# Turning q, k and the normalised attention output with DMA instead of TensorE in an eight-core decoder layer

### Which function is being tuned?

```python
q = rotary(q.reshape(B, L, N_HEADS, DK), pos)
k = rotary(k.reshape(B, L, N_HEADS, DK), pos) * (DK ** -0.5)
def step(R, inp):                       # chunks of 128 tokens
    qc, kc, vc = inp
    s = jnp.einsum('bhid,bhjd->bhij', qc, kc) * dmask[None]
    o = jnp.einsum('bhij,bhjv->bhiv', s, vc) + \
        jnp.einsum('bhid,bhdv->bhiv', qc, R) * xi[None, :, :, None]
    R = R * g_c[None, :, None, None] + \
        jnp.einsum('bhjd,bhjv->bhdv', kc * zeta[None, :, :, None], vc)
    return R, o
...
o = ((o - mu) * lax.rsqrt(var + EPS)).reshape(B, L, D_V) * gn_gain
r = (jax.nn.silu(g_ret) * o).astype(x.dtype)
m = jax.nn.sigmoid(g_a) * a + jax.nn.sigmoid(g_r) * r
x1 = x + rmsnorm(jnp.einsum('bld,de->ble', m, w_out), g_post_mix)
```

### Which lines change?

76 transposing DMAs, issued by SP, write `qkT` (40, one for each step and pair) and the columns of `mT` (36, all tiles but the context's, which TensorE goes on turning). TensorE's turns and ScalarE's copies of these go. SP walks the same list of steps as the other engines, so that its state loads and stores stand between the transposes. The rows of `mT` grow from 1154 to 1168 columns with the data at column 14; `vS` moves to another place, and its copy waits for the last product of the pair before. The turns of tiles 8 and 9 stand earlier in the list of the tail, and ten semaphores of `h2T` become two.

```diff
-    tail = {2: [("tr", 9)], 3: [("sc", 9)], 4: [("ot", 8), ("o", 9), ("z", 9)], 6: [("ot", 9)]}
+    tail = {2: [("tr", 9)], 3: [("sc", 9), ("ot", 8)], 4: [("o", 9), ("z", 9), ("ot", 9)]}
...
-        mT = V("mT", 36928, BF16, "p (k n) -> p k n", k=16)
+        mT = V("mT", 37376, BF16, "p (k n) -> p k n", k=16)[:, :, 14:1168]
...
# TensorE
-                    elif step == "tr":
-                        w.wait_ge(v_rot, (hp, n))
-                        claim(6, 7)
-                        pv = PH(6).bitcast(BF16).rearrange("p (h n) -> p h n", h=4)
-                        for h in range(4):
-                            ins = e.transpose(out=pv[:, h, :], in_=qk[n % 2][:, h, :], identity=identb)
-                        ins.then_inc(p_att.h, p_att.up(("tr", hp, n)))
-                        release((6, 7), (a_T, ("tr", hp, n)))
                     elif step == "sc":
-                        w.wait_ge(a_T, ("tr", hp, n))
+                        w.wait_ge(d_qT[n % 2], (hp, n))
...
-                    elif step == "ot":
+                    elif step == "ot" and ti == CTX:
...
# ScalarE
+                if n == 3:
+                    w.wait_ge(p_att, ("ot", hp, 1))
+                elif n > 3:
+                    w.wait_ge(d_oT[n % 2], (hp, n - 2))
+                elif hp > 0:
+                    w.wait_ge(d_oT[turn_of(n)], (hp - 1, (0, 9, 8)[n]))
...
                     if step == "vb":
                         w.wait_ge(p_v, (hp, n))
+                        if hp > 0:
+                            w.wait_ge(v_m, ("m", hp - 1, 3))
...
-                        w.wait_ge(p_att, ("tr", hp, n))
-                        e.copy(out=qkT[n % 2], in_=PH(6).bitcast(BF16).rearrange("p (h n) -> p h n", h=4)).then_inc(
-                            a_T.h, a_T.up(("tr", hp, n)))
...
# SP
+                for step, n in HP_STEPS:
+                    if step == "qk":
+                        w.wait_ge(v_rot, (hp, n))
+                        if n == 2:
+                            w.wait_ge(v_st, ("qTm", hp))
+                            w.wait_ge(v_st, ("S", hp, 0))
+                        elif n > 2:
+                            w.wait_ge(p_att, ("o", hp, n - 2))
+                        elif hp > 0:
+                            w.wait_ge(p_att, ("o", hp - 1, 8 + n))
+                        e.dma_start_transpose(out=qkT[n % 2], in_=qk[n % 2].rearrange("p h d -> p (h d)")).then_inc(
+                            d_qT[n % 2].h, d_qT[n % 2].up((hp, n), 16))
+                    elif step == "ot" and LOOP[n] != CTX:
+                        w.wait_ge(a_gn, (hp, n))
+                        c0, c1 = cols_of(LOOP[n])
+                        e.dma_start_transpose(out=mT[:, 4 * hp:4 * hp + 4, c0:c1],
+                                              in_=onS if n == 0 else on[n % 2]).then_inc(
+                            d_oT[turn_of(n)].h, d_oT[turn_of(n)].up((hp, n), 16))
...
+                    elif step == "seq":
+                        s = n
+                        w.wait_ge(v_st, ("Rs", hp, s))
+                        e.dma_start(out=nr_s[s, 2 * hp:2 * hp + 2].rearrange("h d v -> d h v"), in_=Rs[s % 4]).then_inc(
+                            d_sto[s % 4].h, d_sto[s % 4].up((hp, s), 16))
+                        if s >= 1 and s + 3 < 16:
+                            load_state(hp, s + 3)
```

More of the change, by code:

```diff
@@ L154, with turn_of @@
                [[0], [1], [2], [3], [4], [5], [6], [7], [8]]]
-def ot_bank(n):
-    return 4 if n == 0 else 3 if n >= 8 else 2
+def turn_of(n):
+    return 2 if n == 0 else n % 2
 def down_slot(i):
@@ L218, in place @@
             return o
-        B_HT, B_MT, B_MISC, B_W, B_F, TOTAL = 0, 40960, 77888, 143936, 209472, 212800
+        B_HT, B_MT, B_MISC, B_W, B_F, TOTAL = 0, 40960, 78336, 143936, 209472, 212800
         place(B_HT, B_MT, ("hT", 40960))
-        place(B_MT, B_MISC, ("mT", 36928))
+        place(B_MT, B_MISC, ("mT", 37376))
         place(B_F, TOTAL, ("tab", 2080), ("identb", 256), ("stat", 512), ("gns", 256))
@@ L230, in build_program @@
         place(A["htok"], B_W, ("mask0", 2048), ("mask1", 2048), ("u", 5120), ("zT", 4640), ("Rf", 2048), ("Rbf", 1024),
[1 row of a table removed]
[1 row of a table added]
               ("STm0", 512), ("STm1", 512), ("kpp0", 512), ("kpp1", 512), ("kS", 512), ("on0", 1024), ("on1", 1024),
               ("uo", 1024), ("bands", 2560), ("wpool", 2048), ("qTm", 8192), ("st", 8192), ("Rb", 4096),
-              ("kppm", 1024), ("spare", 544))
+              ("kppm", 1024), ("vS", 1024), ("spare", 544))
         place(A["st"], B_W, ("sret", 4 * NF), ("sr", 4 * NF), ("sa", 4 * NF))
@@ L288, in build_program @@
         d_wo = [S("d_wo%d" % i) for i in range(16)]
-        d_h2 = [S("d_h2%d" % i) for i in range(10)]
+        d_h2 = [S("d_h2%d" % i) for i in range(2)]
+        d_qT = [S("d_qT%d" % i) for i in range(2)]
+        d_oT = [S("d_oT%d" % i) for i in range(3)]
         d_gf = S("d_gf")
@@ L303, in build_program @@
                   d_np, d_sc0, d_sc, d_nc, d_misc, d_gb] + d_x + d_ht + d_wk[0] + d_wk[1] + d_qk + d_v + d_g + d_mask + d_st + d_sto
-                 + d_wo + d_h2 + [d_gf] + d_bx + d_x1 + d_ut + d_up + d_dn + d_fg + d_fx + d_dx + d_y)
+                 + d_wo + d_h2 + d_qT + d_oT + [d_gf] + d_bx + d_x1 + d_ut + d_up + d_dn + d_fg + d_fx + d_dx + d_y)
         hT = V("hT", 40960, BF16, "p (k n) -> p k n", k=16)
         hT0 = V("hT0", 28672, BF16, "p (k n) -> p k n", k=16)
-        mT = V("mT", 36928, BF16, "p (k n) -> p k n", k=16)
-        Mw = [V("mT", 8192, BF16, "p (k n) -> p k n", boff=9232 * i, k=16) for i in range(4)]
-        Mall = V("mT", 36928, BF16, "p (q n) -> p q n", q=4)
+        mT = V("mT", 37376, BF16, "p (k n) -> p k n", k=16)[:, :, 14:1168]
+        Mw = [V("mT", 8192, BF16, "p (k n) -> p k n", boff=9344 * i, k=16) for i in range(4)]
+        Mall = V("mT", 37376, BF16, "p (q n) -> p q n", q=4)
         h2T = V("hT", 37376, BF16, "p (k n) -> p k n", k=16)[:, :, 14:1168]
@@ L567, in tensor_program @@
                         release((6, 7), (a_z, (hp, n)))
-                    elif step == "ot":
+                    elif step == "ot" and ti == CTX:
                         w.wait_ge(a_gn, (hp, n))
[L570 to L573, removed]
+                        claim(4, 5)
+                        src = on[1]
+                        pv = PH(4).bitcast(BF16)
                         for c in range(4):
@@ L577, in tensor_program @@
                         ins.then_inc(p_att.h, p_att.up(("ot", hp, n)))
-                        release((2 * ob, 2 * ob + 1), (a_T, ("ot", hp, n)))
+                        release((4, 5), (a_T, ("ot", hp, n)))
                     elif step == "sv":
@@ L671, in tensor_program @@
                 for t in range(3 * c + 1, 3 * c + 4):
-                    w.wait_ge(d_h2[t], "all")
+                    w.wait_ge(d_h2[t % 2], t)
                 claim(2 * bank, 2 * bank + 1)
@@ L813, in scalar_program @@
                                ).then_inc(a_z.h, a_z.up((hp, n)))
-                    elif step == "ot":
+                    elif step == "ot" and ti == CTX:
                         w.wait_ge(p_att, ("ot", hp, n))
-                        c0, c1 = cols_of(ti)
-                        pv = PH(2 * ot_bank(n)).bitcast(BF16).rearrange("p (c n) -> p c n", c=4)
-                        e.copy(out=mT[:, 4 * hp:4 * hp + 4, c0:c1], in_=pv[:, :, 128 - (c1 - c0):128]).then_inc(
+                        pv = PH(4).bitcast(BF16).rearrange("p (c n) -> p c n", c=4)
+                        e.copy(out=mT[:, 4 * hp:4 * hp + 4, 0:2], in_=pv[:, :, 126:128]).then_inc(
                             a_T.h, a_T.up(("ot", hp, n)))
@@ L832, in scalar_program @@
                             w.wait_ge(v_st, ("Rs", hp, 15))
+                            w.wait_ge(d_oT[2], (hp, 0))
                             w.wait_own(a_gn)
@@ L853, in scalar_program @@
                 if t > 2:
-                    w.wait_ge(d_h2[t - 2], "all")
+                    w.wait_ge(d_h2[t % 2], t - 2)
                 w.wait_own(a_b)
@@ L1054, in vector_program @@
                             w.wait_ge(a_kpp, (hp, n - 2))
+                            w.wait_ge(d_qT[n % 2], (hp, n - 2))
+                        elif hp > 0:
+                            w.wait_ge(a_kpp, (hp - 1, 8 + n))
+                            w.wait_ge(d_qT[n % 2], (hp - 1, 8 + n))
                         e.tensor_tensor(out=qk[n % 2], in0=t1, in1=t2, op=ALU.add).then_inc(
@@ L1069, in vector_program @@
                     elif step == "tr" and n == 0:
-                        w.wait_ge(a_T, ("tr", hp, 0))
+                        w.wait_ge(d_qT[0], (hp, 0))
                         w.wait_ge(v_st, "zero")
@@ L1120, in vector_program @@
                         ch = 4 * hp + n
-                        w.wait_ge(a_T, ("ot", hp, 9))
+                        w.wait_ge(a_T, ("ot", hp, 1))
+                        for t in (0, 8, 9):
```

(23 more changed lines are left out.)

### What did one profiled run look like?

One profiled execution on the slowest core, in us unless ns is written; L12 is line 12 of the kernel. 1 busy time (PEld: TensorE's weight loads), 2 busy tenths in 40 slices (PEclk: granted clock), 3 DMA queues, 4 the chain that ended last, 5 costly groups with the idle time before them and its releaser, 6 DMA issues.

```text
span 2194.7 us, 33785 instructions; the slowest of 8 cores (2189.3 to 2194.7 us)
## 1 busy us (share of the span) xinstructions
PE 2128.8 (97%) x12672; PEld 1201.9 (55%) x12672; DVE 925.0 (42%) x1689; ACT 815.2 (37%) x1678; POOL 106.4 (5%) x204
## 2 busy tenths in 40 slices
PE   5699999999999999999999999999999999999998
PEld 3356565666665565664445666666666665444443
DVE  4555533453355335432555545454545453000023
ACT  2563531443145215521335555555555553000010
POOL 1000010001000100010000000000000001001000
PEclk9899999999999999999999999999999999999999
DMA  9747382539252834386666333333333335937289
GB/s 157 175 134 152 93 143 32 134 92 150 34 133 74 145 54 126 79 140 129 189 192 128 74 63 73 65 71 66 70 66 69 68 68 103 184 77 132 52 223 303
DMA packets 101516, 247.54 MB, mean 113 GB/s; under 512 B 26334, under 2 KB 64346, under 8 KB 87386
## 3 DMA queue, kind: packets, MB, share of 16 engines
q0 software_dynamic: 28800, 133.95, 36.3%
q1 hardware_dynamic: 69964, 101.99, 15.4%
q10 hardware_dynamic: 2592, 9.44, 1.2%
HBM read 328.68 MB, written 46.35 MB: 171 GB/s over the span
## 4 chain that ended last, share of the span: by engine, by line
PE 90%; DMA 5%; ACT 2%; issue 1%; DVE 1%; POOL 0%; DVEq 0%; ACTq 0%; SPq 0%; POOLq 0%
PE ps L675 31%; PE ps L613 17%; PE ps L691 16%; PE ps L654 6%; PE ps L485 6%; PE ps L476 5%; PE ps L494 3%; DMA arena<-xall 2%; DMA arena<-xs 2%; PE ps L459 1%; PE ps L627 1%; PE ps L504 1%; PE ps L514 1%; PE ps L592 1%; PE ps L598 1%
## 5 line engine op out<-in xcount | busy, mean ns | idle before, releaser
L675 PE MATMUL ps<-arena 128*128 128x384 bf16 (+1 forms) x4224 | 687.9, 326 | 1.2 <-DMA arena<-arena 1.2
L675 PEld LDWEIGHTS ps<-arena 128*128 128x128 bf16 x4224 | 413.2, 98 | 275.8 <-issue 1.6
L613 PE MATMUL ps<-arena 128*128 128x384 bf16 (+1 forms) x2304 | 380.1, 326 | 0.0
L691 PE MATMUL ps<-arena 128*128 128x512 bf16 x1584 | 342.2, 379 | 0.4 <-DVE arena L1238 0.4
L613 PEld LDWEIGHTS ps<-arena 128*128 128x128 bf16 x2304 | 224.5, 98 | 147.1
L691 PEld LDWEIGHTS ps<-arena 128*128 128x128 bf16 x1584 | 155.0, 98 | 187.4 <-issue 0.8
L1193 DVE SCALAR_TENSOR_TENSOR arena<-arena 128x1184 f32<-128x1184 f32 x88 | 127.8, 1452 | 266.4 <-ACT arena L907 258.1
L838 ACT ACTIVATE arena<-ps 128x386 f32<-128x386 f32 x144 | 70.0, 492 | 273.0 <-PE ps L613 234.1
L485 PE MATMUL ps<-arena 128*128 128x512 bf16 x640 | 149.2, 379 | 0.0
L476 PE MATMUL ps<-arena 128*128 128x512 bf16 x640 | 144.6, 379 | 0.0
L654 PE MATMUL ps<-arena 128*128 128x512 bf16 (+1 forms) x640 | 138.6, 379 | 0.8 <-DVE arena L1135 0.8
(11 more groups left out here) (145 smaller groups left out, 1991.9 us busy)
## 6 DMA issues: line engine op xcount, KB each, us to landing
arena<-wup POOLq DMA_DIRECT2D x44, 1024.0 KB, 8.9
arena<-wg POOLq DMA_DIRECT2D x48, 512.0 KB, 12.4
arena<-wdn POOLq DMA_DIRECT2D x44, 512.0 KB, 9.3
arena<-xall SPq DMA_DIRECT2D x17, 1024.0 KB, 7.3
arena<-sr SPq DMA_DIRECT2D x64, 256.0 KB, 3.2
nr_s<-arena SPq DMA_DIRECT2D x64, 256.0 KB, 2.2
x1d<-arena SPq DMA_DIRECT2D x9, 1024.0 KB, 3.8
arena<-x1d SPq DMA_DIRECT2D x9, 1024.0 KB, 13.1
```

Source lines behind the costliest of these rows:

```text
L613: ins = e.matmul(ps[:, bank * 512:bank * 512 + c1 - c0], lhsT=G[i % 6][:, kc, :], rhs=hT[:, kc, 126 + c0:126 + c1], start=(kc == 0), stop= ...
L675: ins = e.matmul(ps[:, bank * 512:bank * 512 + c1 - c0], lhsT=wb[:, kc, hf * 128:(hf + 1) * 128], rhs=h2T[:, kc, c0:c1], start=(kc == 0), ...
L691: ins = e.matmul(PSf(bank), lhsT=actT[:, kc, 128 * t:128 * t + 128], rhs=DS[down_slot(pc)][:, kc % 4, :], start=(kc == 0), stop=(kc == NJ ...
```

### How fast was the old version?

| | before |
|---|---|
| time, median of 3 runs | 2198.5 us (2195.39 to 2302.91) |
| the profiled execution: time; span of its slowest core | 2196.29 us; 2194.7 us |
| TensorE matmul busy | 2128.8 us (97%) |
| VectorE, ScalarE, GpSimd busy | 925.0, 815.2, 106.4 us |
| chain of waits that ended last | TensorE 90%, DMA 5%, ScalarE 2%, issue 1%, VectorE 1% |
| DMA queues, share of 16 engines' time | 36.3% software, 15.4% and 1.2% hardware |

### What happened to the run time?

New time over old: 1.016, so slower.

The changed kernel takes 2232.6 us (2229.1 to 2235.6) against 2197.6 us before: a ratio of 1.016, 95% interval 1.0139 to 1.0181. It is 1.6% slower where 1.2% faster was forecast. In a slower state of the chip, into which some executions of any kernel fall, one run before took 2302.9 us; the medians in this document count such runs, which moves them by about 1 us at most, and the ratios leave them out.

A forecast was written before the change was run, and what follows sets the result against it. TensorE was taken to bound the loop; 22 us from the turns of q and k plus 8 us from the output's gave 30 us saved, little given back: 2171 us, 1.2% less, range 2163 to 2197 us.

The forecast's parts named there:

- The saving: Loop over token tiles: TensorE's dropped turns save 22 us for q and k, 8 us for the output, 30 us.
- this wait ends early: Loop: transposes of q and k, judged by larger ones landing in 4.3 us, finish within 13.7 us, before the scores.
- A few stalls in the gates, little given back: Gate products after the loop: a few stalls for the output's turns while weights load; little given back, no size stated.
- The rival for "slower": Late transposes delay SP's state loads and stores, holding TensorE 2 us in 40 loop steps: 2248 us; chance 0.09.

### Why was the prediction wrong?

**The saving was sized right.** The forecast took 22 us for the turns of q and k, with the stall before them, and 8 us for those of the output, 30 us in all. With all these turns left out, and no DMA in their place, the kernel took 2164.7 us against 2196.5 us before: 31.8 us. The split between the two was not measured.

**The step that failed is "this wait ends early".** It set the slack of a steady step, the 13.7 us from the end of a tile's rotation to its scores, against the landing of nine larger transposing DMAs, 4.3 us, and concluded that no step waits. Those nine run in another stage. The DMA engines are not idle there, but GpSimd's queue moves nothing; nearly all of the traffic is SP's own queue, as the kernel before shows from 1057 to 1168 us:

```profile
q1 hardware_dynamic: 18800, 19.92, 60.5%
```

The slack was right, 13.0 us at the start of the second pair; the landing there was 20.1 us, and 30.1 at the first pair, though the median of the forty is 2.8. From 425 to 505 us of the changed kernel, where GpSimd's queue moves nothing either, seven turns of q and k land in 2.4 to 4.8 us. One number from a stage without GpSimd's loads was used for all forty.

**The main cause of the slowdown:** at the start of each pair of heads GpSimd loads six gate weights of 512 KB, and the turn of q and k of step 0, issued while they load, lands 18.0 to 30.1 us later. TensorE stood still for it four times, 36.3 us in all. When each weight load was held until a turn had landed (in a kernel with plain copies for the turns, which took 2230.9 us with the loads in place), these waits vanished and the time fell to 2183.0 us, with SP's own loads where they were. That plain copies stand for transposing ones here rests on their times, 2230.9 and 2232.6 us, and on their waits, 33.9 and 36.3 us.

**"A few stalls in the gates, little given back" was also too small.** The last turn of the output meets the reloading of weights at the loop's end; VectorE's gate products wait for it, and TensorE waits until VectorE frees its banks: 13.7 us. Behind each wait of over 5 us the granted clock was at its lower level, 1.2 GHz: 3.9 us at 0.50 after the wait of the second pair, where sixteen projections took 3.62 us instead of 1.91. Against the kernel without turns, the projections of 256 columns took 83.2 instead of 76.4 us and the gates' matmuls 383.5 instead of 378.8: 11.5 us. So the cost is 36.3 + 13.7 + 7.6 (VectorE's lag at the scores and states) - 1.3 (the same kind of wait in the kernel without turns) + 11.5 = 67.8 us, and the medians differ by 67.9. That closeness is in part luck: the spans of the profiled cores of these two kernels differ by 65.9 us; TensorE's other work took 4.1 us more in the changed one, and before the pairs it waited 5.9 us less, which brings the sum to 66.0. On the other cores of the changed kernel the scores waited 28.1 to 44.4 us and the gates 0.6 to 9.1. With only the first turn of q and k and the last of the output in each pair put back on TensorE, the kernel with plain copies took 2175.2 us.

**The rival for "slower" named the wrong place.** It priced 2 us in each of forty steps, 80 us, through state loads and stores that SP issues late. The loss had nearly that size, but 8 of the 76 DMAs carried 55.7 of 66.2 us in the kernel with plain copies, and holding GpSimd's loads, not SP's, took most of it away.

**What could have been read before.** In each pair's step 0 the old kernel already had a DMA of the same 128 KB issued by SP, the store of `np_s`. It goes to HBM and is issued a few microseconds later than the turn. Its row among the DMA issues of the kernel before (KB each, median us to landing) gives the landing at that place, which costs nothing there because TensorE doesn't wait for it:

```profile
np_s<-arena SPq DMA_DIRECT2D x4, 128.0 KB, 19.5
```

Set against 13 us of slack, this row forecasts four waits of 6.5 us, 26 us by that estimate, where 36.3 were measured. It hangs on the weights as the turn does: with the weight loads held it reads

```profile
np_s<-arena SPq DMA_DIRECT2D x4, 128.0 KB, 2.5
```

and over the eight cores 2.4 to 5.8 us, against 18.0 to 19.7 in the kernel before.

**Two rules of the Trainium skill beside this.** The Trainium skill's page "DMA: Bandwidth & Descriptors", in the section "Issuing engines are not separate DMA queues", says that DMAs issued from different engines share the same sixteen DMA engines. The trace agrees: with GpSimd's queue at 70.8% and SP's at 32.0% of their time, SP's turn took 20.1 us at the second pair. The Trainium skill's page "Advanced Engine Details and Errata", in the section "X-Bar Transpose (TRN2)", says that transposing DMAs are as fast as ordinary ones. The runs nearly agree for this size: medians to landing of 2.8 and 2.4 us, and 2232.6 and 2230.9 us for the whole kernel.

What stays open: how the engines share their time between the queues, and how much SP's own loads add to the late landing. With plain copies in pieces four times as long the waits fell only from 33.9 to 30.5 us.

### What carries over to other kernels?

Cost a DMA that stands on a dependence by its landing at that very point of the kernel, next to what loads there, not by the landing of the same instruction elsewhere: look for any DMA of like size and issuer at that point. A stream of forty is only as good as its worst few, so give the first and last of a loop, where weights load, to an engine that does them without a DMA, or hold loads that aren't needed yet until the urgent transfer has landed; here one line that makes each of six loads wait recovered 47.9 of the 66.2 us that the plain copies cost. And count behind each long stall of TensorE the microseconds at the lower clock.

### What did the runs show of the hardware?

A transposing DMA of 128 KB of q and k held SP's issue for 1.18 us in the median and 11.84 at the longest, at the second pair's start; a plain copy in 256-byte pieces held it for 0.60 and 1.64 on the profiled core. The two kernels take the same time, 2232.6 and 2230.9 us, so this difference isn't what made the change slow.

With the transposing DMA of the first pair's last output in flight (300.57 to 319.5 us), the traffic beside it fell on the profiled core. The view of the DMA engines from 290 to 330 us (busy share in tenths, then GB/s, each for 1 us) of the changed kernel:

```profile
DMA  1000099999978989808996622289999999799999
GB/s 34 8 0 0 4 180 172 164 143 106 115 147 180 238 146 168 22 13 20 36 30 17 25 17 17 24 96 233 240 246 197 244 221 197 165 194 211 180 180 172
```

and of the kernel with plain copies, with a copy issued at 299.61:

```profile
DMA  0001799968999999999999899899999998960006
GB/s 8 0 0 12 102 205 180 156 98 172 229 188 180 163 165 206 175 179 214 138 128 162 120 177 167 150 197 202 175 206 184 158 182 148 165 120 0 0 16 41
```

From 306 to 316 us the first moves 13 to 36 GB/s with 512 KB and 1 MB loads outstanding, the second never less than 98 while it loads. Two more cores of the changed kernel show such a stretch while this DMA is in flight, of 33 to 69 and of 8 to 49 GB/s for 8 and 11 us; the other five, and all of the kernel with plain copies, stay under 70 GB/s for at most 2 us while it is in flight. It landed 14.7 to 18.9 us after its issue on the three cores with such a stretch, and 3.3 to 9.7 on the others. Why is not known, and since the two kernels take the same time it isn't what made the change slow.
